# Orders of ScalarE, VectorE and TensorE from the latent queries to the router changed at eight hand-overs

**Profiler page.** How to read it: one execution, slowest core, us unless ns; L and a number is a source line. 1 busy time by engine, 2 the same in 40 slices (tenths; PEclk the granted TensorE clock), 3 DMA queues, 4 the chain that set the end, 5 groups by cost and what they waited for, 6 DMA issues and landing times.

```text
span 690.3 us, 8960 instructions; the slowest of 8 cores (681.2 to 690.3 us)
## 1 busy us (share of the span) xinstructions
PE 647.1 (94%) x3264; PEld 512.7 (74%) x3264; DVE 594.6 (86%) x1011; ACT 451.7 (65%) x572; POOL 31.4 (5%) x19
## 2 busy tenths in 40 slices
PE   3999998999988979999999999999999999999995
PEld 3999765888776746666677878777788778777783
DVE  1798478699877855999989999999999989899996
ACT  2437666433458575545689988989667777677774
POOL 1000000000000001661000000000000000000000
PEclk9999999999999999999999999999999999999999
DMA  8999985200219979899999999989999999999992
GB/s 242 335 337 330 332 268 189 78 0 1 73 51 306 334 264 295 292 305 336 336 340 330 337 308 302 338 301 331 274 338 344 348 339 329 339 345 348 344 330 101
DMA packets 28634, 191.01 MB, mean 277 GB/s; under 512 B 3336, under 2 KB 3592, under 8 KB 6960
## 3 DMA queue, kind: packets, MB, share of 16 engines
q1 hardware_dynamic: 27728, 187.31, 80.7%
q10 hardware_dynamic: 864, 3.15, 1.7%
HBM read 189.92 MB, written 0.52 MB: 276 GB/s over the span
## 4 chain that ended last, share of the span: by engine, by line
PE 54%; DVE 23%; DMA 16%; ACT 4%; issue 1%; SPq 0%; DVEq 0%; ACTq 0%
DVE rest_part L415 14%; PE ps L532 9%; PE ps L527 9%; PE ps L528 9%; DMA ring<-vtab 8%; PE ps L540 8%; PE ps L591 5%; PE ps L559 4%; PE ps L560 3%; PE ps L561 3%; DMA ring<-wfront 3%; ACT hi_part L910 2%; DMA xtok<-xtok 2%; PE ps L567 2%; DVE hot L1571 2%; DVE hot L1569 1%
## 5 line engine op out<-in xcount | busy, mean ns | idle before, releaser
L415 DVE TENSOR_TENSOR rest_part<-ring,hi_part 128x1024 fp32r<-128x1024 f32 x264 | 309.0, 1219 | 48.3 <-ACT hi_part L910 47.5
L910 ACT ACTIVATE hi_part<-ring 128x1024 fp32r<-128x1024 f32 x276 | 275.9, 1056 | 100.0 <-DMA ring<-vtab 51.0
L527 PE MATMUL ps<-hi_part,a_hi 128*128 128x512 f32 x256 | 103.4, 404 | 3.6 <-ACT hi_part L910 2.3
L528 PE MATMUL ps<-hi_part,a_lo 128*128 128x512 f32 x256 | 100.1, 391 | 0.0
L527 PE MATMUL ps<-hi_part,x_hi 128*128 128x512 f32 x232 | 97.6, 421 | 1.9 <-DVE x_lo L1460 1.9
L528 PE MATMUL ps<-hi_part,x_lo 128*128 128x512 f32 x232 | 90.6, 390 | 0.0
L532 PE MATMUL ps<-rest_part,a_hi 128*128 128x512 f32 x256 | 80.7, 396 | 0.2
L532 PE MATMUL ps<-rest_part,x_hi 128*128 128x512 f32 x232 | 71.6, 390 | 0.0
L1218 DVE SCALAR_TENSOR_TENSOR conv<-u,vec,conv 128x128 f32<-128x128 f32 x240 | 65.3, 344 | 0.0
L527 PEld LDWEIGHTS ps<-hi_part,a_hi 128*128 128x128 f32 x256 | 48.1, 188 | 15.4 <-issue 2.3
L532 PEld LDWEIGHTS ps<-rest_part,a_hi 128*128 128x128 f32 x256 | 46.9, 188 | 14.6 <-DVE rest_part L415 5.0
(11 more groups left out here) (257 smaller groups left out, 965.6 us busy)
## 6 DMA issues: line engine op xcount, KB each, us to landing
ring<-utab SPq DMA_DIRECT2D x64, 1024.0 KB, 7.4
ring<-vtab SPq DMA_DIRECT2D x64, 1024.0 KB, 10.3
ring<-wfront SPq DMA_DIRECT2D x35, 1024.0 KB, 10.0
xall<-xall SPq DMA_DIRECT2D x8, 512.0 KB, 20.3
xtok<-xtok ACTq DMA_DIRECT2D x5, 512.0 KB, 11.7
xtok<-xtok SPq DMA_DIRECT2D x3, 512.0 KB, 22.0
wkv<-wkv SPq DMA_DIRECT2D x1, 1280.0 KB, 20.5
wq<-wq SPq DMA_DIRECT2D x1, 1024.0 KB, 18.1
```

What stands on the lines that cost most here:

```text
L415: eng.tensor_tensor(rest_part[place], ring[place], hi_place(q), ALU.subtract).then_inc(S["lo_" + lo_engine(q)], 1)
L527: mm(to, x_h, hi[:, k, :], start=first, stop=False)
L528: mm(to, x_l, hi[:, k, :], start=False, stop=False)
L910: fn(hi_place(q), ring[:, s % RING, q % 2], ACT.Copy).then_inc(S["hi_ready"], 1)
```

**Timings so far.**

| what | value |
|---|---|
| median of 3 runs | 692.47 us |
| profiled execution, its own time | 692.25 us |
| its span (slowest core, core 5) | 690.3 us |
| spans of the eight cores | 681.2 to 690.3 us |
| granted TensorE clock of the cores | 0.986 to 0.993 |
| busy, TensorE / VectorE / ScalarE | 647.1 / 594.6 / 451.7 us |
| read from HBM | 189.92 MB, 276 GB/s over the span |

**Task.**

```python
z = rms_norm(x) @ w_in            # glu_a, glu_b, q_c, c_kv, k_rope, gate_c, gate_m
u = glu_a * sigmoid(glu_b)
y = silu(layer_norm(depthwise_conv31(u) + dw_b)) @ w_pw
q = rms_norm(q_c) @ w_q_up        # 8 heads, rotary part turned
k, v = rms_norm(c_kv) @ w_kv_up   # rotary key shared
o = softmax(mask(q @ k.T * scale)) @ v @ w_o
h = x + (sigmoid(gate_c) * y + sigmoid(gate_m) * o) @ w_out
s = rms_norm(h) @ peer_w_q        # router: scores against 2 x 128 keys, top 16 of each, top 16 of the sums
h = h + sum_k gelu(u_tab[idx_k] . rms_norm(h)) * g_k * v_tab[idx_k]
out = rms_norm(h)
```

**Patch.** Nothing is computed otherwise; instructions of the same kind and number stand elsewhere. The first half of the first weight slot is issued by SyncE behind the own tokens, not by ScalarE beside them. ScalarE rounds gate panel 2 behind the latent queries, VectorE takes its rests behind the keys. The taps between heads are dealt out anew. At the last two heads ScalarE rounds three pieces before the gate and squares the centred conv before it rounds the values; the mean's product stands ahead of the last probabilities' transposes, the variance's ahead of `value_up(1)`. The variance root comes before the other roundings, and the last two attention pieces behind `y_hi`. Behind that, `merged_rest(1)`, the residuals and their low parts come before rests that stood ahead of them.

```diff
@@ -59,7 +59,7 @@
 POOL_PANELS = 6
 HI_RING = 5
 SPLIT = 1024
-HEAD_TAPS = (2, 8, 2, 8, 2, 8)
+HEAD_TAPS = (4, 9, 2, 9, 2, 8)
 KV_BANKS = 7
 
 
@@ -116,19 +116,20 @@
     scores(0)
     scores(1)
     for h in range(HEADS):
+        if h == HEADS - 1:
+            job(("lnmean",), [1], "dve")
         job(("probsT", h), [4, 5], "dve")
         if h == HEADS - 2:
             job(("gate", 3), [0], "act", S_GATE + 7)
         if h == HEADS - 1:
-            job(("lnmean",), [1], "dve")
             job(("vup", 0), [2], "dve")
         if h + 2 < HEADS:
             scores(h + 2)
         if h % 2:
             for m in range(LC):
                 job(("attend", h // 2, m), [6 + m], "act")
+    job(("lnvar",), [0], "dve")
     job(("vup", 1), [3], "dve")
-    job(("lnvar",), [0], "dve")
     job(("mlaout", 0), [4], "dve", S_MLAOUT + 1)
     job(("mlaout", 1), [5], "dve", S_MLAOUT + 3)
     job(("convout", 0), [2], "dve", S_CONVOUT + 1)
@@ -444,6 +445,7 @@
         load(vec[:], d["vecs"], S["vec_in"])
         load(xown[:, 0:half], d["xown"][:, 0:half], S["xown_in"][0])
         load(xown[:, half:KC], d["xown"][:, half:KC], S["xown_in"][1])
+        load(first[:, 0:SPLIT], d["wfront"][0, :, 0:SPLIT], S["first_in"])
         load(first[:, SPLIT:2 * SPLIT], d["wfront"][0, :, SPLIT:2 * SPLIT], S["slot_in"][0])
         load(tabs[:], d["tabs"], S["tabs_in"])
         for s in range(1, RING):
@@ -699,6 +701,10 @@
         scores(0)
         scores(1)
         for h in range(HEADS):
+            if h == HEADS - 1:
+                wait_banks(pe, "lnmean")
+                pe.wait_ge(S["lnsum_ready"], 1)
+                done(mm(ps[:, 1, 0:P], ones, lnsum[:, 0, :], start=True, stop=True))
             wait_banks(pe, "probsT", h)
             pe.wait_ge(S["p_ready"], h + 1)
             for t in range(KT):
@@ -708,9 +714,6 @@
             if h == HEADS - 2:
                 gate(3, 0)
             if h == HEADS - 1:
-                wait_banks(pe, "lnmean")
-                pe.wait_ge(S["lnsum_ready"], 1)
-                done(mm(ps[:, 1, 0:P], ones, lnsum[:, 0, :], start=True, stop=True))
                 value_up(0)
             if h + 2 < HEADS:
                 scores(h + 2)
@@ -726,10 +729,10 @@
                                      probsT_lo[:, t, :], t == 0, t == KT - 1)
                     done(last)
 
-        value_up(1)
         wait_banks(pe, "lnvar")
         pe.wait_ge(S["lnsum_ready"], 2)
         done(mm(ps[:, 0, 0:P], ones, lnsum[:, 1, :], start=True, stop=True))
+        value_up(1)
         wait_banks(pe, "mlaout", 0)
         for g in range(2):
             wait_read(pe, "vup", g)
@@ -856,8 +859,6 @@
             sc.wait_ge(S[var_sem], count)
             fn(ap, ap if src is None else src, ACT.Sqrt).then_inc(S[out_sem], 1)
 
-        sc.dma_start(ring[:, 0].rearrange("p a b -> p (a b)")[:, 0:SPLIT],
-                     d["wfront"][0, :, 0:SPLIT]).then_inc(S["first_in"], 16)
         for n in range(2):
             sc.wait_ge(S["xown_in"][n], 16)
             part = slice(n * KC // 2, (n + 1) * KC // 2)
@@ -959,7 +960,6 @@
             wait_job(sc, "qup", g)
             read_out(fn(flat(qT[:, 4 * g:4 * g + 4, :]), ps[:, 5 + g, :], ACT.Copy), "qup", g)
         gate(1, 0)
-        round_panel(S_GATE + 4)
         for g in range(2):
             wait_job(sc, "qrot", g)
             read_out(fn(flat(qext[0:ROPE, 4 * g:4 * g + 4, :]), ps[0:ROPE, 1 + g, :], ACT.Copy), "qrot", g)
@@ -970,6 +970,7 @@
                 fn(flat(qlatT_hi[:, m, 4 * g:4 * g + 4, :]), ps[:, 3 + 2 * m + g, :], ACT.Copy,
                    scale=col(C_KG + m)).then_inc(S["hi_parts"], 1)
 
+        round_panel(S_GATE + 4)
         wait_read(sc, "qrot", 1)
         sc.wait_ge(S["mask_in"], 32)
         fn(flat(qext_hi[:]), flat(qext[:]), ACT.Copy).then_inc(S["ext_hi_ready"], 1)
@@ -1017,12 +1018,12 @@
             fn(probsT_hi[:, :, (h % 2) * P:(h % 2 + 1) * P], ps[:, 4:6, :].rearrange("p a (t q) -> p (a t) q", q=P),
                ACT.Copy).then_inc(S["hi_parts"], 1)
             if h == HEADS - 2:
+                round_pieces(2 * S_MLAOUT, 2 * S_MLAOUT + 3)
                 gate(3, 0)
-                round_pieces(2 * S_MLAOUT, 2 * S_MLAOUT + 3)
             if h == HEADS - 1:
-                values_rounded(0)
                 sc.wait_ge(S["centred"], 1)
                 fn(flat(lnsq[:]), flat(conv[:]), ACT.Square).then_inc(S["lnsq_ready"], 1)
+                values_rounded(0)
             if h + 2 < HEADS:
                 softmax(h + 2)
             if h % 2:
@@ -1030,14 +1031,14 @@
                     wait_job(sc, "attend", h // 2, m)
                     read_out(fn(flat(olatT[:, m, h - 1:h + 1, :]), ps[:, 6 + m, 0:2 * P], ACT.Copy,
                                 scale=vec[:, V_KG + m:V_KG + m + 1]), "attend", h // 2, m)
-        round_pieces(2 * S_MLAOUT + 3, 2 * S_MLAOUT + 5)
+        root("lnvar_ready", 1, "lnrstd_ready", own_rs[:, 0:P])
         values_rounded(1)
-        root("lnvar_ready", 1, "lnrstd_ready", own_rs[:, 0:P])
-        round_pieces(2 * S_MLAOUT + 5, 2 * S_MLAOUT + 8)
+        round_pieces(2 * S_MLAOUT + 3, 2 * S_MLAOUT + 6)
         sc.wait_ge(S["ln_ready"], 1)
         silu(0, KC)
         sc.wait_ge(S["silu_ready"], 1)
         fn(y_hi[:], conv[:], ACT.Copy).then_inc(S["y_hi_ready"], 1)
+        round_pieces(2 * S_MLAOUT + 6, 2 * S_MLAOUT + 8)
 
         def merged_rounded(g):
             wait_job(sc, "mT", g)
@@ -1327,7 +1328,6 @@
         read_out(dv.tensor_tensor(t2, two, cos, ALU.mult), "qrope")
         wait_read(v, "qrope")
         dv.tensor_tensor(halves(qrot)[1], t1, t2, ALU.add).then_inc(S["qrot_ready"], 1)
-        rests(2 * S_GATE + 8)
         taps(5)
 
         for m in range(LC):
@@ -1342,6 +1342,7 @@
                 rest_of(ckvT_lo[:, m, cols], ckvT_hi[:, m, cols], ps[:, 2 * m + g, :], None, "ckvT", m, g)
         v.wait_ge(S["ext_hi_ready"], 2)
         dv.tensor_tensor(kext_lo[:], kext[:], kext_hi[:], ALU.subtract).then_inc(S["ext_lo_ready"], 1)
+        rests(2 * S_GATE + 8)
 
 
         def row_max(h):
@@ -1374,7 +1375,7 @@
             divide(h)
             probs_rest(h - 1)
             if h + 1 < HEADS:
-                taps(4)
+                taps(4 if h > 1 else 0)
                 if h == HEADS - 2:
                     rests(2 * S_GATE + 12)
                 row_max(h + 1)
@@ -1382,22 +1383,21 @@
         assert taps_done[0] == KC // 2 * TAPS
         v.wait_ge(step, linked[0])
         dv.tensor_reduce(lnsum[:, 0, :], conv[:].rearrange("p c q -> p q c"), AX.X, ALU.add).then_inc(S["lnsum_ready"], 1)
-        rests(2 * S_MLAOUT, 1)
-        probs_rest(HEADS - 1)
         wait_job(v, "lnmean")
         read_out(dv.tensor_scalar(own_rs[:, 0:P], ps[:, 1, 0:P], 1.0 / D, None, ALU.mult), "lnmean")
         wait_read(v, "lnmean")
         dv.tensor_tensor(conv[:], conv[:], own_rs[:, 0:P].unsqueeze(1).to_broadcast([P, KC, P]),
                          ALU.subtract).then_inc(S["centred"], 1)
+        probs_rest(HEADS - 1)
+
         def values_rest(g):
 
             rest_of(flat(oT_lo[:, 4 * g:4 * g + 4, :]), flat(oT_hi[:, 4 * g:4 * g + 4, :]), ps[:, 2 + g, :], None, "vup", g)
 
-        values_rest(0)
-        rests(2 * S_MLAOUT + 1, 2)
         v.wait_ge(S["lnsq_ready"], 1)
         dv.tensor_reduce(lnsum[:, 1, :], lnsq[:].rearrange("p c q -> p q c"), AX.X, ALU.add).then_inc(S["lnsum_ready"], 1)
-        rests(2 * S_MLAOUT + 3, 1)
+        values_rest(0)
+        rests(2 * S_MLAOUT, 3)
 
 
         def mla_branch(n):
@@ -1422,18 +1422,18 @@
             wait_job(v, "out", n)
             read_out(dv.tensor_tensor(h_own[:, cols], ps[:, n, :], h_own[:, cols], ALU.add), "out", n)
 
-        values_rest(1)
         wait_job(v, "lnvar")
         read_out(dv.tensor_scalar(own_rs[:, 0:P], ps[:, 0, 0:P], 1.0 / D, EPS, ALU.mult, ALU.add), "lnvar")
         wait_read(v, "lnvar")
         dv.reciprocal(own_rs[:, 0:P], own_rs[:, 0:P]).then_inc(S["lnvar_ready"], 1)
-        rests(2 * S_MLAOUT + 4, 1)
         v.wait_ge(S["lnrstd_ready"], 1)
         dv.tensor_tensor(conv[:], conv[:], own_rs[:, 0:P].unsqueeze(1).to_broadcast([P, KC, P]),
                          ALU.mult).then_inc(S["ln_ready"], 1)
-        rests(2 * S_MLAOUT + 5, 3)
+        values_rest(1)
+        rests(2 * S_MLAOUT + 3, 3)
         v.wait_ge(S["y_hi_ready"], 1)
         dv.tensor_tensor(y_lo[:], conv[:], y_hi[:], ALU.subtract).then_inc(S["y_lo_ready"], 1)
+        rests(2 * S_MLAOUT + 6, 2)
         mla_branch(0)
         rests(2 * S_CONVOUT, 4)
         mla_branch(1)
@@ -1443,21 +1443,22 @@
         merged_rest(0)
         rests(2 * S_OUT, 2)
         conv_branch(1)
-        rests(2 * S_OUT + 2, 4)
+        rests(2 * S_OUT + 2, 2)
         merged_rest(1)
-        rests(2 * S_OUT + 6, 2)
-
-        v.wait_ge(S["x_in"], 16)
-        rests(2 * S_ROUTER, 1)
-        residual(0)
-        rests(2 * S_ROUTER + 1, 2)
-        residual(1)
-        rests(2 * S_ROUTER + 3, 1)
-
-        for g in range(2):
+        rests(2 * S_OUT + 4, 4)
+
```

(9 more changed lines are left out.)

**After the run.** The edit saved 1.3% of the run time.

The changed kernel takes 683.9 us (683.03 to 684.11, 4 runs). Against the kernel before, the ratio is 0.987 (95% interval 0.9857 to 0.9883): 9.0 us of 692.5, between 8.1 and 9.9. The forecast was 686.0 us.

What follows compares the result with a forecast made beforehand. TensorE was taken to set the pace where the change acts; 2.0 + 2.8 - 0.5 + 2.2 = 6.5 us off 692.5 gave 686.0 us, range 681.5 to 691.0.

Steps and rivals of the forecast that it cites:

- TensorE bounds this stretch, and what it wins is carried to the end: Before the router: TensorE sets the pace, transfers idle some 35 us; gains reach the end unless the table stream gives some back.
- Latent queries: Low parts of the latent queries: the 2.9 us wait goes, the panel's rests come just ahead of the scores; 2.0 us kept.
- Heads: Attention heads, first pair and last probabilities: of 4.1 us of waits for the probabilities' low parts, 2.8 us are won.
- Attention and conv projections: Projections after attention: y_lo comes sooner (1.6 us), but TensorE wants the last two attention pieces some 2 us early; net loss 0.5.
- Output to router: Output projection to router: residuals and low parts stop waiting behind router panels; of 1.7 + 1.8 + 1.9 us, 2.2 won.
- Start: Kernel start: own tokens land sooner than after 8.96 us, the first weights later; 0 us.

**Why the prediction was right, and where a step missed.**

Main cause. Eight hand-overs were re-ordered, and TensorE stands still 6.5 us less between the gates and the router (14.7 to 8.2 us, mean of eight cores). Behind the removed stalls its clock falls less often (9.4 to 5.5 us at half level), worth 1.9 us more by estimate. In the mean of the cores TensorE reaches the v table 8.4 us sooner; the last product of the slowest core comes 8.0 us sooner, and the times show 9.0 (8.1 to 9.9). The clock's part is a mean: the slowest core of either trace spent the same 10.2 us at half level. The forecast was 6.5 us.

- *TensorE bounds this stretch, and what it wins is carried to the end.* Right. The mean of the cores is 8.3 us ahead at the u table and 8.4 at the v table. In the v table the transfers run at their limit (DMA share 1.00, 330 to 346 GB/s in the kernel after), and 1.2 us of the mean were given back, but of the 8.2 us by which the last core comes sooner to the v table only 0.2. The Trainium skill, HBM Reference, Specifications (TRN2), has two cores share a domain, each with about 358 GB/s when both stream; the trace stays a little under that.
- *Latent queries, 2.0 us.* Too high. Between 1.2 (comparison) and 1.7 (that edit put back) up to the first scores. As forecast, the 2.9 us wait went and the gate's rests now make TensorE wait ahead of the scores, but for 1.7 us, where the term left 0.9 for it. On three cores the clock fell to half behind this new wait and stayed there into the scores, which costs 0.45 us more in the mean. The old wait also was 1.0 to 3.1 us by core, and the row read was that of a core near the top.
- *Heads, 2.8 us of 4.1 us of waits.* 2.9 us from the first scores to the end of the attention products, but made up otherwise. Only the wait ahead of the last products shrank, by 2.2 us (2.8 to 0.6). The 1.3 us at the first pair was not won: three shorter waits with the same sum stand there. The size came true because the clock gave 1.3 us that no term held, less the 0.45 us just named and 0.1 of small change. With ScalarE's rounding of the three pieces put back behind the gate, 3.6 us were lost in this stage, and 4.4 us of the time.
- *Attention and conv projections, net loss 0.5.* 0.0 measured. TensorE waits 1.9 us for the pieces behind `y_hi`, as foreseen (some 2 us); the earlier `y_lo` pays for it, and one fall of the clock replaces another.
- *Output to router, 2.2 of 5.4 us.* This is the step that missed: 4.6 us in the comparison, 4.1 with this part alone in the kernel before (ratio 0.9946, 0.9924 to 0.9967), 4.4 with this part alone put back. The forecast held that ScalarE still waits for a transfer there and so keeps most of the waits, 3.2 of 5.4 us. It does wait, 3.95 us instead of 4.35 (core 5), and x is still rounded behind it; but what had held up the low part of x was VectorE's rests of two router pieces ahead of it. With these moved behind, 1.5 us of the 5.4 are left on the slowest core, and in the mean the stage has 3.4 us less waiting (5.2 to 1.8). The other 1.1 us is the clock: between 244 and 254 us five of the eight cores stood at half level for a while in the kernel before (2.1 us per core in the mean, worth half), four with the part put back, and none in the kernel after or with the part alone.
- *Start, 0.* TensorE is 0.4 us late in the mean, about the spread between executions, and with the start put back the ratio was 0.9884 (0.9866 to 0.9902), not to be told from the whole change's 0.987.
- *Left out: the clock.* No term had it. The chain of the kernel before showed it, in steps of 0.43 us for one product behind the waits where the others take 0.23 (start, us, what; core 5):

```profile
219.04 0.43 PE ps L527
219.47 0.43 PE ps L528
...
220.63 0.23 PE ps L527
```

A kernel that filled the 2.8 us wait with 22 unused products, and changed nothing else, was 1.6 us faster (ratio 0.9977, 0.9959 to 0.9996), and the products behind it took 6.0 us on all cores instead of 7.3 to 7.5 on seven.

How the output stage gave more than its term is seen in two rows of each trace. Kernel before, core 5: the router's first split piece lands, and VectorE starts on the low part of x 7.7 us later, since it takes two pieces' rests first and the second one waits for ScalarE, which rounds that piece behind the second half of x:

```profile
242.02 1.06 ACT L910 ACTIVATE hi_part<-ring 128x1024 fp32r<-128x1024 f32 x1 [4.35 <-DMA ring<-wfront]
249.68 1.28 DVE L1460 TENSOR_TENSOR x_lo<-xnT,x_hi 128x512 fp32r<-128x512 f32 x2
```

Kernel after, core 5: the first half is begun 2.8 us after the landing, and the second 4.7 us after it:

```profile
233.36 1.06 ACT L911 ACTIVATE hi_part<-ring 128x1024 fp32r<-128x1024 f32 x1 [3.95 <-DMA ring<-wfront]
...
236.14 0.69 DVE L1453 TENSOR_TENSOR x_lo<-xnT,x_hi 128x512 fp32r<-128x512 f32 x1 [0.73 <-ACT x_hi L1054]
238.05 0.69 DVE L1453 TENSOR_TENSOR x_lo<-xnT,x_hi 128x512 fp32r<-128x512 f32 x1
```

So the total came out near partly by luck: the latents were taken too high, the output stage too low, and the clock, left out, made up for a wait that was not won at the heads. The range (681.5 to 691.0) held the time. What stays open: how the head taps and the earlier variance would fare alone, which was not tried; why the mean of the cores gives back 1.2 us in the v table; and why the clock stayed up on one of eight cores behind the same 2.8 us.

**What to carry to other kernels.**

Where engines hand over in fixed lists, put what the next engine waits for ahead of every rounding or rest that has slack, and ask of each moved item who now waits for it: two of the moved ones here made new waits of 1.7 and 1.9 us, and the clock fell behind both on some cores. A stall of TensorE can cost more than its length: the 2.8 us one here cost 1.3 us more in the products behind it. Look for that in the granted clock and in products that take twice their usual time. Read the wait on several cores before it goes into a sum; one here was 2.9 us on the slowest core and 1.0 on another.

**What the runs showed of the hardware.**

The granted clock had two levels in every profiled execution, 1.00 and 0.50. The last attention products, 48 of 128x256, took 6.0 us at full and 7.3 to 7.5 us where the clock fell behind the 2.8 us wait (up to 8.7 us on single cores of two other runs with that wait). That same wait brought it down on seven cores and left it up on one; waits of 1.7 and 1.9 us brought it down too, on three and on seven cores of the kernel after; and one kernel took 5.5 us per core at half level in one execution where its near twin (only the start differed) took 3.0. The Trainium skill, TensorE: Matmul & The Clock Gate, What's actually happening, tells of these two levels, 1.2 and 2.4 GHz, and of an activity monitor that is not in step with the program. The trace agrees, with the one core of eight that was spared, and with products of 512 columns that start 0.43 us apart at half level and 0.23 at full.
